# Attention heads that also carry eight W_ada pieces and half of the output projection of eight tiles, with the causal mask cleared by GpSimd

### What does this kernel compute?

```python
# D=1024, T=2048, 8 MoBA and 8 FoX heads of 64
sh1, sc1, gt1, sh2, sc2, gt2 = split(silu(c) @ w_ada + b_ada, 6)
hn = rms_norm(x, g_mix) * (1 + sc1) + sh1
mq, mk, mv, fq, fk, fv, f_logit = split(hn @ w_in)   # QK-norm on all q, k; partial rotary on mq, mk
o_moba = block-sparse causal attention(mq, mk, mv)   # 256-key blocks, top 3 past blocks and the own one
o_fox = causal softmax(fq @ fk.T * scale + cum[q] - cum[k]) @ fv
x = x + gt1 * (concat(o_moba, o_fox) @ w_out)
hn = rms_norm(x, g_ffn) * (1 + sc2) + sh2
u = causal_conv3(hn @ w_up); a, val = split(u)
x = x + gt2 * ((silu(a) * val) @ w_down)
```

### What does the change do?

The late W_ada pieces leave the projection: they are computed in the MoBA heads 1 to 7, in 12 parts of two slots each, through PSUM bank 7, with weights loaded into two other buffers. For tiles 0 to 7 the MoBA half of the output projection (four of eight contraction pieces) is computed in the FoX heads 9 to 15, 512 columns at a time through bank 7, and VectorE adds it to x; the output projection's loop then does the other four. W_out and the x tiles are loaded earlier for that, and W_out is multiplied by gt1 in heads 8 to 10. The mask matmuls go: GpSimd sets the upper triangle of each diagonal block of P to zero after the exponential, and the PV matmuls wait for it. `LOOK` goes from 3 to 4, P has six buffers for five, the normalised head output (`oN`) has one buffer for two, and a head's first scores wait for only two of its four transposed groups.

```diff
-    wlate = [sb(FQ_O + 8192 * q_, 8 * 512, BF16).rearrange("p (k c) -> p k c", k=8) for q_ in range(2)] + wch[2:3]
...
-    NPT = 5
-    pt = [sb(B3.take(2048), 1024, BF16) for _ in range(NPT - 1)]
-    pt.append(sb(t2_o + 3 * 4096, 1024, BF16))
-    oN = [sb(B3.take(4096), 2048, BF16).rearrange("p (i d) -> p i d", i=NT) for _ in range(2)]
+    NPT = 6
+    pt = [sb(B3.take(2048), 1024, BF16) for _ in range(NPT)]
+    oN = sb(B3.take(4096), 2048, BF16).rearrange("p (i d) -> p i d", i=NT)
     assert B3.p <= slab_o
     OT_O = (LIMIT - 8 * T * 2) // 64 * 64
     oT = sb(OT_O, 8 * T, BF16).rearrange("p (k t) -> p k t", k=8)
+    wlate = [sb(o_, 8 * 512, BF16).rearrange("p (k c) -> p k c", k=8) for o_ in (t2_o, OT_O + 3 * 8192)]
...
-    LATE = [(4, 0), (4, 1), (3, 0), (3, 1), (2, 0), (2, 1), (5, 0), (5, 1)]
+    LATE = [(2, 0), (2, 1), (4, 0), (4, 1), (3, 0), (3, 1), (5, 0), (5, 1)]
...
-    for q_, n in enumerate((41, 46, 51, 56, 61, 66, 80, 92)):
-        BEFORE.setdefault(n, []).append(("L", q_))
-        BEFORE.setdefault(n + 2, []).append(("LD", q_))
...
-    LOOK = 3
+    LOOK = 4
...
+    MASKS = {}
+    mask_count = {}
+    done_ = 0
+    for n in range(NSL):
+        s_ = n % SLOTS
+        for b_ in range(2):
+            o_ = b_ * 512
+            at = []
+            for (c, j) in HEAD_BANKS[2 * s_ + b_]:
+                if j >= 4 * c:
+                    at.append(o_)
+                o_ += min(512, 512 * (c + 1) - 128 * j)
+            if at:
+                MASKS.setdefault(n, []).append(at)
+                done_ += 1
+        mask_count[n] = done_
+
+
+    GRP = (0, 2, 1, 3)
     TJ = {}
-    for hg in range(15):
-        for grp in range(4):
-            TJ[SLOTS * hg + (3, 5, 8, 13)[grp]] = (hg + 1, grp)
-
-    RJ = {SLOTS * 15 + (3, 5, 8, 13)[r_]: r_ for r_ in range(4)}
-    TURNS = max(TJ) + 1
-
-    t_before = {n: sum(1 for n_ in TJ if n_ < n) + 4 for n in TJ}
+    for hg in range(1, 16):
+        for q_, t_ in enumerate((6 - SLOTS, 11 - SLOTS, 16 - SLOTS, 4)):
+            TJ[SLOTS * hg + t_] = (hg, q_)
+    QK_NEED = {0: 2, 4: 3, 8: 4}
+
+    RJ = {SLOTS * 15 + (6, 8, 11, 14)[r_]: r_ for r_ in range(4)}
+    TURNS = NSL
+
+
+    EU = {}
+    eu_load = {}
+    ada_done = [4]
+    ada_ord = {}
+    places = iter([SLOTS * h_ + t_ for h_ in range(1, 8) for t_ in (1, 13)])
+    for p_, (seg_, half_) in enumerate(LATE):
+        for part in (range(2) if seg_ in (2, 5) else (None,)):
+            n = next(places)
+            EU[n], EU[n + 1] = (p_, part, 0), (p_, part, 1)
+            ada_done.append(ada_done[-1] + 1)
+            ada_ord[(p_, part)] = ada_done[-1]
+        if p_ + 2 < len(LATE):
+            eu_load[n + 1] = (p_ + 2, ada_done[-1])
+    assert ada_done[-1] == 16 and not set(EU) & set(TJ)
+
+
+    YP = 8
+    FU = {}
+    turns = {9: (13,), 10: (1, 8, 13), 11: (1, 8, 13), 12: (1, 8, 13), 13: (1, 13), 14: (1, 8, 13), 15: (1,)}
+    places = [SLOTS * h_ + t_ for h_ in turns for t_ in turns[h_]]
+    assert len(places) == 2 * YP
+    for q_, n in enumerate(places):
+        FU[n], FU[n + 1] = (q_, 0), (q_, 1)
+    assert not set(FU) & (set(TJ) | set(RJ))
+
+    bank7 = sorted([(n, "T") for n in TJ] + [(n, "E") for n in EU if EU[n][2] == 0]
+                   + [(n, "F") for n in FU if FU[n][1] == 0] + [(n, "R") for n in RJ])
+    before7 = {}
+    seen = {"T": 4, "E": 4, "F": 0, "R": 0}
+    prev = "T"
+    for n, kind in bank7:
+        before7[n] = (prev, seen[prev])
+        seen[kind] += 1
+        prev = kind
+
+    WOUT_AFTER = {SLOTS * 8 + 4: (0,), SLOTS * 8 + 9: (1, 2), SLOTS * 9 + 4: (3,), SLOTS * 9 + 9: (4, 5),
+                  SLOTS * 10 + 4: (6,), SLOTS * 10 + 9: (7,)}
...
+        def load_x(tiles):
+            for i in tiles:
+                e.dma_start(out=x1[:, i, :], in_=x_t[i]).then_inc(x_in[i], 16)
+
+        def load_wout(p_):
+            if p_ >= 2:
+                e.wait_ge(wout_sb, p_ - 1)
+            e.dma_start(out=stage[p_ % 2], in_=woutv[:, p_, :]).then_inc(wout_in[p_ % 2], 16)
...
+                if pr == 3:
+                    if c == 0:
+
+                        e.wait_ge(qk_ps, 32)
+                        load_wout(0)
+                        load_wout(1)
+                    load_x(((0,), (1, 2, 3), (4, 5, 6), (7,))[c])
+                    if c == 3:
+                        load_wout(2)
+                        load_wout(3)
+                        load_wout(4)
+                elif pr == 4 and c >= 1:
+                    load_wout(4 + c)
+                elif pr == 5 and c == 3:
+
+                    e.wait_ge(wout_sb, 8)
+                    load_x((8,))
+                elif pr == 7:
+                    if c == 0:
+
+                        e.wait_ge(qk_ps, 64)
+                    load_x(((9, 10), (11, 12), (13,), (14, 15))[c])
...
-        for p_ in range(8):
-            e.wait_ge(wout_in[p_ % 2], 16 * (p_ // 2 + 1))
-            if p_ == 0:
-
-                e.wait_ge(pv_ps, 8 * SLOTS)
-                e.wait_ge(mod_sb, 12)
-            e.tensor_tensor(out=woutb[:, p_, :], in0=stage[p_ % 2], in1=gtb[:, 0:1024], op=ALU.mult).then_inc(wout_sb, 1)
+        e.wait_ge(pj_ps, NU)
+        load_late(0)
+
+        e.wait_ge(gain_sb, 32)
+        e.wait_ge(rope_sb, 32)
+        e.wait_ge(gate_ps, 8)
+        load_late(1)
+        for n in range(NSL):
+            if n in MASKS:
+                e.wait_ge(p_sb, n + 1)
+                for at in MASKS[n]:
+                    if len(at) == 2:
+
+                        w_ = at[1] - at[0]
+                        lo = min(at[0], 1024 - 2 * w_)
+                        both = pt[n % NPT][:, lo:lo + 2 * w_].rearrange("p (b q) -> p b q", b=2)[:, :, at[0] - lo:at[0] - lo + 128]
+                        e.affine_select(out=both, in_=both, pattern=[[0, 2], [1, 128]], compare_op=ALU.is_ge, fill=0.0,
+                                        base=0, channel_multiplier=-1).then_inc(msk_sb, 1)
+                    else:
+                        blk = pt[n % NPT][:, at[0]:at[0] + 128]
+                        e.affine_select(out=blk, in_=blk, pattern=[[1, 128]], compare_op=ALU.is_ge, fill=0.0,
+                                        base=0, channel_multiplier=-1).then_inc(msk_sb, 1)
+            if n in eu_load:
+                p_, done_n = eu_load[n]
+                e.wait_ge(ada_ps, done_n)
+                load_late(p_)
+            for p_ in WOUT_AFTER.get(n, ()):
+                e.wait_ge(wout_in[p_ % 2], 16 * (p_ // 2 + 1))
+                if p_ == 0:
+
+                    e.wait_ge(pv_ps, 8 * SLOTS)
+                    e.wait_ge(mod_sb, 8)
+                e.tensor_tensor(out=woutb[:, p_, :], in0=stage[p_ % 2], in1=gtb[:, 0:1024], op=ALU.mult).then_inc(wout_sb, 1)
...
+        def free7(n):
+
+            kind, count = before7[n]
+            e.wait_ge({"T": qk_sb, "E": mod_sb, "F": yp_sb, "R": row_sb}[kind], count)
+
+        for n in range(NSL + LOOK):
...
+                if hg == 0:
+                    if s_ == 0:
+                        e.wait_ge(qk_sb, 4)
+                elif s_ in QK_NEED:
+                    e.wait_ge(qk_sb, 4 * hg + QK_NEED[s_])
...
-                        diag = j >= 4 * c
-                        last = mm(bank[:, o_:o_ + N], kT[0:W, j * 128:(j + 1) * 128], qT[0:W, q0:q0 + N],
-                                  True, not diag)
-                        if diag:
-                            last = mm(bank[:, o_:o_ + 128], ident_b, tribias_b, False, True)
+                        last = mm(bank[:, o_:o_ + N], kT[0:W, j * 128:(j + 1) * 128], qT[0:W, q0:q0 + N], True, True)
...
+                free7(n)
+                hg_, q_ = TJ[n]
+                qk_transposes(hg_, GRP[q_])
+            if n in EU:
+                p_, part, step = EU[n]
+                seg, wl = LATE[p_][0], wlate[p_ % 2]
+                if step == 0:
+                    free7(n)
+                    e.wait_ge(adal_in[p_ % 2], 16 * (p_ // 2 + 1))
+                if part is None:
+                    for jj in range(2 * step, 2 * step + 2):
+                        for k in range(8):
+                            last = mm(pbank(7)[:, jj:jj + 1], wl[:, k, jj * 128:(jj + 1) * 128], scb16[:, k:k + 1], k == 0, k == 7)
+                else:
+                    for k in range(4 * step, 4 * step + 4):
+                        last = mm(pbank(7)[:, 0:256], scbc3[:, k, :], wl[:, k, part * 256:(part + 1) * 256], k == 0, k == 7)
+                if step == 1:
+                    last.then_inc(ada_ps, 1)
+            if n in FU:
+                q_, step = FU[n]
+                i, cb = q_ // 2, q_ % 2
+                if step == 0:
+                    free7(n)
+                    if q_ == 0:
+                        e.wait_ge(wout_sb, 4)
+                    if cb == 0 and i % 4 == 0:
+                        e.wait_ge(oT_in[0][i // 4], 32)
+                        e.wait_ge(oT_in[1][i // 4], 32)
+                for p_ in (2 * step, 2 * step + 1):
```

(95 more changed lines are left out.)

### What does the profiler show before the change?

How to read it: one execution, slowest core, us unless ns; L and a number is a source line. 1 busy time by engine, 2 the same in 40 slices (tenths; PEclk the granted TensorE clock), 3 DMA queues, 4 the chain that set the end, 5 groups by cost and what they waited for, 6 DMA issues and landing times.

```text
span 1049.3 us, 21362 instructions; the slowest of 8 cores (1042.0 to 1049.3 us)
## 1 busy us (share of the span) xinstructions
PE 983.0 (94%) x7461; PEld 528.6 (50%) x7534; DVE 640.7 (61%) x957; ACT 554.7 (53%) x746; POOL 296.1 (28%) x320
## 2 busy tenths in 40 slices
PE   0589999999999999999999999999999999999998
PEld 0345555444567666766644444444444444444443
DVE  1367336577453233232359899974997559866985
ACT  3377334344899999998954454510545015412430
POOL 1134555723000000250029844320243103310330
PEclk9999999999899999998999999999999999999999
DMA  9984447312011101369523433320342104220216
GB/s 244 289 235 99 81 82 121 58 25 41 2 23 22 17 18 17 97 140 220 151 38 71 109 76 86 61 41 1 81 100 42 21 3 112 50 37 16 66 78 242
DMA packets 51975, 86.91 MB, mean 83 GB/s; under 512 B 36384, under 2 KB 36384, under 8 KB 49440
## 3 DMA queue, kind: packets, MB, share of 16 engines
q1 hardware_dynamic: 46544, 59.32, 20.0%
q0 software_dynamic: 5328, 26.23, 15.1%
HBM read 94.99 MB, written 8.39 MB: 99 GB/s over the span
## 4 chain that ended last, share of the span: by engine, by line
PE 78%; DVE 8%; issue 6%; DMA 5%; ACT 2%; SPq 1%; DVEq 0%; ACTq 0%
PE psum L618 68%; PE psum L801 7%; DVE arena L1236 5%; DMA arena<-x 5%; DVE arena L979 2%; PE psum L641 2%; PE psum L667 1%; ACT arena L946 1%; ACT arena L887 1%; ACT arena L914 1%; DVE arena L1184 0%; DVE arena L1056 0%; PE psum L731 0%; SPq L401 0%; SPq L399 0%
## 5 line engine op out<-in xcount | busy, mean ns | idle before, releaser
L618 PE MATMUL psum<-arena 128*128 128x512 bf16 (+7 forms) x4565 | 888.9, 342 | 53.8 <-DVE arena L1028 36.9
L618 PEld LDWEIGHTS psum<-arena 128*128 128x128 bf16 (+4 forms) x4638 | 390.0, 99 | 449.0 <-issue 71.8
L946 ACT ACTIVATE arena<-psum 128x1024 bf16<-128x1024 f32 x272 | 252.5, 1077 | 10.2 <-PE psum L618 7.7
L1236 DVE SCALAR_TENSOR_TENSOR arena<-psum,arena 128x1023 f32<-128x1023 f32 (+1 forms) x176 | 224.4, 1280 | 29.2 <-ACT arena L971 18.9
L979 DVE TENSOR_TENSOR arena<-psum,arena 128x1024 f32<-128x1024 f32 (+7 forms) x254 | 174.2, 701 | 89.6 <-PE psum L618 73.0
L612 POOL TENSOR_TENSOR arena<-arena 128x1024 bf16<-128x1024 f32 x44 | 107.9, 2453 | 302.5 <-ACT arena L949 245.1
L971 ACT ACTIVATE arena<-psum,arena 128x1024 f32<-128x1024 f32 x88 | 105.7, 1202 | 78.0 <-PE psum L618 63.1
L801 PEld LDWEIGHTS psum<-arena 128*128 128x128 bf16 x2176 | 98.1, 98 | 49.4 <-issue 14.7
L801 PE MATMUL psum<-arena 128*128 128x65 bf16 x2176 | 112.1, 195 | 7.2 <-DVE arena L979 5.1
L970 ACT ACTIVATE arena<-psum 128x2 f32<-128x2 f32 x44 | 7.5, 170 | 184.3 <-PE psum L618 177.0
L1184 DVE RECIPROCAL arena<-psum 128x4 f32<-128x4 f32 x64 | 11.7, 183 | 144.5 <-PE psum L801 144.3
(11 more groups left out here) (90 smaller groups left out, 376.8 us busy)
## 6 DMA issues: line engine op xcount, KB each, us to landing
arena<-x SPq DMA_DIRECT2D x32, 512.0 KB, 11.8
arena<-w_up POOLq DMA_DIRECT2D x22, 512.0 KB, 5.2
arena<-w_down SPq DMA_DIRECT2D x22, 512.0 KB, 4.0
arena<-w_ada SPq DMA_DIRECT2D x4, 2048.0 KB, 31.0
arena<-w_ada POOLq DMA_DIRECT2D x8, 1024.0 KB, 7.7
out<-arena SPq DMA_DIRECT2D x15, 512.0 KB, 2.7
arena<-w_in POOLq DMA_DIRECT2D x6, 1024.0 KB, 9.4
arena<-w_out SPq DMA_DIRECT2D x8, 512.0 KB, 4.5
```

The source lines that it names most:

```text
L618: return e.matmul(out, lhsT=lhsT, rhs=rhs, start=start, stop=stop)
L946: e.activation(out=pt[n % NPT], in_=psum[:, ((n + 2) % 3) * 1024:((n + 2) % 3) * 1024 + 1024], func=AF.Exp).then_inc(p_sb, 1)
L1236: return e.scalar_tensor_tensor(out=cbuf[:, c_lo:c_hi], in0=src, scalar=cw[:, q_, ch:ch + 1], in1=cbuf[:, c_lo:c_hi], op0=ALU.mult, op1=AL ...
```

### How long did it take before?

| quantity | value |
|---|---|
| times of three executions, us | 1049.40, 1049.79, 1050.89 |
| profiled execution, span of the slowest core (core 4), us | 1049.3 |
| spans of the 8 cores, us | 1042.0 to 1049.3 |
| busy, us: TensorE, VectorE, ScalarE, GpSimd | 983.0, 640.7, 554.7, 296.1 |
| exponentials (L946): count, busy us, idle before them us | 272, 252.5, 10.2 |
| PV matmuls (L801): count, busy us, idle before them us | 2176, 112.1, 7.2 |
| GpSimd multiplies of W_out by gt1 (L589): count, busy us | 8, 18.7 |
| GpSimd selection of 128x128 fp32 in the setup (L455), mean ns | 297 |

### What happened to the run time?

New time over old: 1.0123, so slower.

The changed kernel takes 1064.58 us (median of four executions, 1061.30 to 1065.48) against 1050.34 us of the kernel before on the same chip: ratio 1.0123, interval 1.0102 to 1.0144. It is slower by 1.2%, and the measured time lies outside the predicted range of 1024 to 1043 us. A kernel's time is a median over all its executions, while a ratio leaves out those in which one half of the chip ran slower at a lower clock, so the two need not agree exactly.

A forecast was written before the change was run, and what follows sets the result against it. It took TensorE to bound the projection, ScalarE the attention heads, and VectorE and GpSimd beside TensorE the output projection's start. 1049.8 - 11 (projection) - 5 (output projection) - 1 (ScalarE's waits) = 1033 us, 1024 to 1043 in 8 of 10 cases.

The forecast's parts named there:

- the moved work was counted as free in the heads: Attention heads: moved matmuls and departing mask matmuls counted at no cost, with a microsecond back from ScalarE's 10 us of waits.
- 119 slots with 0.25 us of TensorE's slack each: Heads 1 to 7: 30 us of room, less four transpose groups a head, for the work removed from the projection.
- The projection: minus 11 us forecast: Projection, TensorE-bound: removing 32 matmuls of 512 columns and 128 of one column, all on TensorE's path, saves 11 us.
- the forecast's prices: Projection: 7.4 us for 32 matmuls of 512 columns, 3.8 us for 128 of one column.
- The stage behind the heads: minus 5 us forecast: Output projection: 64 matmuls, 14 us of TensorE, leave; up-projection of the second token half starts at about 65 us, not 70.
- The reason given: Output projection: VectorE and GpSimd still need 3.2 us and more for each of 16 tiles; the up-projection waits for the last.
- The rival: Head boundaries: GpSimd's selections delay PV matmuls, starving ScalarE 2 us a head, 32 us; about 1065 us; slower given 0.06.

### Why was the prediction wrong?

**The main cause.** The attention heads had hardly any time of TensorE to give. The change moved 28 parts of TensorE's work into 13 heads (the W_ada pieces fill heads 1 to 6, two parts each, and not 1 to 7 as the change was described; the output projection's parts lie in heads 9 to 15), and the attention became 20.4 us longer (259.2 to 279.6, medians over the cores), while the two stages that lost this work became only 6.7 and 1.3 us shorter. With the output projection alone put back behind the heads the kernel took 1054.60 us (ratio 1.0032 to the kernel before), with the W_ada pieces alone put back 1057.58 (1.0064), with both put back 1049.07 (0.9984). With both put back, heads 10 to 14 take 15.7 to 15.9 us; in the changed kernel those of them with three parts of the output projection take 17.4 to 17.8. Two smaller causes are in the 20.4 us, of some 4 us in head 4 and 1.4 us (median) in head 9; both are told below.

**The step that failed: the moved work was counted as free in the heads.** For the W_ada pieces the forecast set 119 slots with 0.25 us of TensorE's slack each, 30 us, against their 11 us and counted no cost; for the 14 us of matmuls that leave the output projection it counted no cost in the heads that take them, and gave no reason. With that part put back the attention was 12.2 us shorter, with the W_ada pieces put back 13.6. A plain slot does take 0.68 us of TensorE and 0.93 of ScalarE, and the slots give 4.2 us of slack a head. But the four groups of transposes take 1.8 of them, and they were named without a price. The four ends of chunks (a chunk is 512 queries of a head) were left out altogether: there TensorE waits for VectorE to normalise the last sums and free PSUM bank 6, 1.6 us a head where it is measured (4 x 0.39). That leaves about 0.8 us, and the change put 1.7 us (four steps of 0.43) to 2.6 us (six steps) into most of these heads. Waits for VectorE were in the profile before, 7.2 us idle ahead of all PV matmuls, and looked small; with both moves undone they are 23.9 us on one core, and that core's ScalarE idles 2.1 us in the whole stage. Once a head is full, such waits delay the exponentials. With bank 6 freed by a VectorE copy ahead of the normalisation, and all moved work kept, the kernel went from 1064.58 us (ratio 1.0123) to 1056.39 us (1.0052), and heads 5 and 6, with W_ada parts, from 17.4 and 17.0 us to 15.9. The heads with three parts still took 16.5 to 17.9 us; their work alone is 15.9 (17 x 0.68 + 4 x 0.45 + 6 x 0.43). Heads 7 and 8 fell to 15.5 and 15.4 us there, or 0.90 us an exponential, so even 0.25 us a slot was a little too much.

**The projection: minus 11 us forecast, minus 6.7 measured.** The pieces did leave TensorE's path, but not all of it was the path. In the last third of the projection (32 units of eight matmuls) most squares of ScalarE follow each other at 1.79 us before and after the change, above the 1.72 us of TensorE's eight matmuls (8 x 0.215), with VectorE and ScalarE working in turns:

```profile
257.78 0.30 ACT L1011 ACTIVATE arena<-arena 128x8 f32<-128x8 f32 x1 [1.01 <-DVE arena L1159]
257.99 0.58 ACT L1017 ACTIVATE arena<-psum 128x512 f32<-128x512 f32 x1
259.58 0.30 ACT L1011 ACTIVATE arena<-arena 128x8 f32<-128x8 f32 x1 [1.01 <-DVE arena L1159]
259.79 0.58 ACT L1017 ACTIVATE arena<-psum 128x512 f32<-128x512 f32 x1
```

These are ScalarE's rows of the changed kernel; the squares start at 257.99 and 259.79, and each square root waits 1.0 us for VectorE. Three of the eight pieces lay in that third, and their leaving shortened it by 3.9 us on every core (61.6 to 57.7 us from its first square to its last), where the forecast's prices give 3 x 1.85 = 5.5. The rest of the difference varies from execution to execution. With both moves undone the first exponential comes at 267.4 us; in the three kernels with the W_ada pieces moved, whose projection is the same, it comes at 260.6, 259.3 and 257.8, so the pieces were worth 6.7 to 9.6 us.

**The stage behind the heads: minus 5 us forecast, minus 1.3 measured.** The reason given held: TensorE lost 14 us of work and then waited for the transposed rows of the last tile, which came 67 us after the last exponential on the slowest core, where the forecast had 65. What was left out is the clock after such a wait. TensorE's timeline and the stretches around it, on the slowest core of the changed kernel (behind a stretch and its length stand the busy us of TensorE, its weight loads, VectorE, ScalarE and GpSimd, then the granted clock, the DMA share and GB/s):

```profile
611.31 13.04 PE L693 MATMUL psum<-arena 128*128 128x512 bf16 x46 [7.96 <-DMA arena<-arena]
```

```profile
590.00:600.00 10.00, 10.00 (x48) 4.56 (x47) 9.48 (x10) 4.11 (x9) 10.00 (x7) 1.00 0.37 71
600.00:610.00 10.00, 3.35 (x16) 1.32 (x14) 8.63 (x8) 6.69 (x11) 8.27 (x6) 0.85 0.47 93
610.00:620.00 10.00, 8.69 (x27) 3.36 (x28) 5.07 (x7) 2.56 (x3) 2.01 (x1) 0.63 0.46 115
620.00:630.00 10.00, 10.00 (x48) 4.48 (x46) 9.26 (x10) 4.69 (x5) 5.25 (x3) 1.00 0.49 101
```

TensorE idled 7.96 us, and the granted clock was 0.85 and 0.63 in the two stretches around the end of this wait: parts of both at the lower level of 1.2 GHz. In the second stretch a clock of 0.63 means 7.4 us at that level; 1.3 of them were still the wait, so some 6 us of matmuls ran at half speed, which is 3 us lost. By this estimate two us of the later row and three of the clock come to 5 us on this core, which covers the 3.7 us that the median over the cores is short of the forecast. In the kernel before, this wait is 0.7 us at most on any core, and the granted clock is 1.00 from 580 to 630 us. The Trainium skill, "TensorE: Matmul & The Clock Gate", "What's actually happening", says that the clock halves after TensorE has been idle and that activity brings it back; the trace agrees, 0.63 after the wait and 1.00 from 620 us on.

**The rival.** The prediction named 1065 us for the case that GpSimd's selections hold TensorE up by 2 us in every head. The time is that, the mechanism is not: with both moves undone and the selections in place the kernel has the ratio 0.9984 (0.9967 to 1.0000) to the kernel before, and heads 1 to 8 and 10 to 14 take 15.5 to 16.1 us (medians over the cores). In one place, though, the selections do hold TensorE up. GpSimd also multiplies W_out by gt1 in heads 8 to 10, between selections; where a piece of W_out lands late, GpSimd waits for it, and the next selections wait behind it. With both moves undone this made TensorE wait 3.22 us on one core, the granted clock was 0.84 and 0.82 in the two stretches of 10 us around it, and head 9 took 21.4 us. GpSimd's idle time ahead of that multiplication was 0.7 to 2.1 us on the four cores where head 9 took 16.1 to 16.2 us, and 2.8 to 5.2 on the other four, where it took 17.1 to 22.8. In the changed kernel head 9 takes 16.3 to 20.5 us and is longest on cores 6 and 7, the two with the longest spans (1060.3 and 1062.7 us); there TensorE waited 1.4 and 2.6 us in one piece for a selection. In the kernel before, where no PV matmul waits for GpSimd, head 9 takes 15.9 to 16.0 us on every core. No run moved the multiplications out of the selections' way, so what that would give back on the slowest core is not measured.

**What held.** The exponentials set the pace of the other heads without moved work, a plain slot costs TensorE 0.68 us, and the stage behind the heads is held by VectorE, GpSimd and the transposed rows once TensorE has less to do.

### What carries over to other kernels?

Before work is moved under an engine that looks like the only bound, add up the other engine's whole period, with its transposes, its hand-overs and its waits for third engines, and not only the commonest slot: here 4.2 us of slack a head shrank to about 0.8. A wait that costs little today is part of the price as soon as the engine that waits is full. An engine that takes over a step of the innermost loop should not also wait for loads between these steps, as GpSimd did for W_out. And work taken from a stage that ends in a chain of other engines comes back as a wait, behind which TensorE may start at half clock.

### What did the runs show of the hardware that was not expected?

Head 4 is the longest of the changed kernel on every core, 20.2 to 23.2 us, where its neighbours take some 17.3, and the selection and the waits for VectorE do not explain that. TensorE stops in the middle of a group of transposes, between two matmuls with no wait between them, and the clock falls behind it (rows of the timeline, and of the stretches, of one core; "issue" stands where the profile shows nothing that the engine waited for):

```profile
333.00 0.22 PE L716 MATMUL psum<-arena 128*72 128x128 bf16 x1
...
335.66 0.58 PE L716 MATMUL psum<-arena 128*72 128x128 bf16 x4 [2.44 <-issue]
```

```profile
320.00:330.00 10.00, 9.06 (x181) 6.95 (x178) 2.22 (x6) 8.91 (x11) 2.72 (x8) 1.00 0.87 120
330.00:340.00 10.00, 7.34 (x78) 4.98 (x75) 2.76 (x8) 5.90 (x7) 1.55 (x4) 0.76 0.98 171
340.00:350.00 10.00, 9.47 (x127) 6.49 (x125) 2.33 (x9) 7.39 (x8) 1.61 (x4) 0.72 0.12 25
```

The DMA share is 0.87 and 0.98 there, with W_ada pieces being loaded, and heads 3 and 4 hold the pieces of 16 matmuls of one column in a slot, many short instructions. With these pieces in the projection head 4 takes 15.7 to 15.8 us on all cores, so in head 4 the stall comes with the moved pieces or their loads. The kernel before has a stall of the same kind without them, in head 12 on five of its eight cores (1.0 to 1.6 us); on one of these:

```profile
474.27 0.53 PE L641 MATMUL psum<-arena 128*70 128x128 bf16 x6 [1.57 <-issue]
```

The DMA share was 1.01 there from 470 to 490 us, the granted clock 0.78 and 0.70, and heads 12 and 13 of that core took 18.7 and 18.9 us. That TensorE ran out of instructions fits: in the records of the instruction queue a 16 KB packet began at 333.2 us, 0.975 us long, and the stall shown first ended at 335.66; in the run with PSUM bank 6 freed early the longest stall, 7.55 us, ended at 350.1, after a packet at 347.8 that came 14.5 us behind the one before it; on all eight cores of the changed kernel the stall in head 4 ended 2.2 to 3.1 us after the start of such a packet, and the five of head 12 in the kernel before 2.3 to 2.4. The Trainium skill, "Runtime: NRT & Kernel Launch", "Instruction fetch mechanics", says that each engine fetches its instructions by DMA in blocks of 16 KiB and that this is mostly hidden; here it would not have been. No run isolates it from the loads or from the number of instructions, so this cause stays argued; what is shown is that the stall, with the clock behind it, lengthens head 4 by some 4 us against its neighbours.
